# Eight weight slots in one ring instead of six, and the last sums, norm and stores by halves

## The chip, the cores and the metric

The kernel runs on one core of a Trainium2 chip. Its engines are TensorE (PE), VectorE (DVE), ScalarE (ACT), GpSimd (POOL) and SyncE (SP); each has an instruction queue of its own, and they meet at semaphores. In this kernel SP issues all transfers between HBM and the on-chip memory. The metric is the device time of one execution in microseconds; the time of a kernel is the median of its runs.

## The reference

One residual block over 256 tokens of width 1024, all in float32. A mixing part (a norm, one projection of 9488 columns, two recurrent branches, two output projections and a merge) comes first, and then a mixture of experts and a last norm:

```python
def _clamped_swiglu(gu):
    glu, lin = gu[..., ::2], gu[..., 1::2]
    glu = jnp.minimum(glu, SWIGLU_LIMIT)
    lin = jnp.clip(lin, -SWIGLU_LIMIT, SWIGLU_LIMIT)
    return glu * jax.nn.sigmoid(SWIGLU_ALPHA * glu) * (lin + 1.0)
...
    def expert_block(args):
        xblk, e = args
        gu = xblk @ w_gu[e] + b_gu[e]
        return _clamped_swiglu(gu) @ w_down[e] + b_down[e]
...
        x = x + _moe(h, router_w[l], router_b[l], w_gate_up[l], b_gate_up[l], w_down[l], b_down[l])
    return _rmsnorm(x, norm_final)
```

There are 32 experts, and each token goes to four. One expert has 8 MB of gate-and-up weights (1024 x 2048) and 4 MB of down weights (1024 x 1024); all 32 are 403 MB.

## The kernel before, in words

The mixing part is written out by hand for each engine, in a fixed order. Then comes the loop over the experts, which all run, whatever the router chose: each takes up to 64 of its tokens in one pass (a second pass follows only where an expert has more). Per expert PE multiplies the gathered tokens with the gate-and-up weights (L952), adds the biases as a product with a row of ones (L959), gathers tokens for a later expert (L935), adds the previous result to the sums of all tokens (`scatter`, L927), transposes the activations (L973) and multiplies with the down weights (L982). DVE does the clamping and copying between, ACT the sigmoid (L1319).

The weights of an expert come as six tiles of 2 MB, each 128 partitions x 4096 floats: four of gate and up, two of down. SP issues them in the order of use, with the two rows of biases (`biases`, 4 KB each) behind the fourth tile. Before, each of the six has a slot of its own: three in `ring`, three in `scr`, the two on-chip buffers that held weights and working data in the mixing part. A slot is filled again when PE has used it up: `gu_used` counts the used gate-and-up tiles and `dn_used` the down tiles, and SP waits for a count ahead of each transfer. The bias rows have one place, and the next ones wait for `brow_used`. SP works through its queue strictly in order, so whatever stands behind a wait is held up with it.

The first expert's six tiles are loaded during the end of the mixing part, as `ring` and `scr` become free: three at the time of the output projections, the others as the counts of finished projection pieces (`pj_ready`) release the panels of `ring`. The third buffer, `arena` (11 regions R[0] to R[10] of 2048 floats), holds the working tiles of the experts: router tables, gathered tokens, activations, bias rows.

Behind the loop PE adds the last expert's results (`scatter(..., last=True)`), two of four PSUM banks at a time; DVE adds them to `x` (L1801); ACT squares and sums each of the two token groups (L1328) and takes a root (L1330); DVE inverts it (L1805), writes the output (L1806), and SP stores it (L409). "Token group" is 128 tokens, one per partition.

In the lines below, `S(name)` is a semaphore and `col`, `par`, `small` are small constants and statistics.

Of the kernel before, what the change touches and what calls it, by code (L numbers as in the profile page):

```python
# [116 lines left out]
def hybrid_block(nc, A, slots=SLOTS):  # L117
    ctx = ExitStack()
    with ctx:
# [126 lines left out]
        h2T = W3[1]  # L246
        rt_w = R[3][:, 0:256].rearrange("p (k e) -> p k e", k=KT)
        rt_b = R[3][:, 256:288]
        tab = R[2][:, 0:34 * 4].rearrange("p (e w) -> p e w", e=34)
        lg, sel, gt, tmp32 = (R[2][:, 256 + 64 * n:320 + 64 * n].rearrange("p (c e) -> p c e", c=2) for n in range(4))  # L250
        top, topi = R[2][:, 512:528].rearrange("p (c e) -> p c e", c=2), R[2][:, 528:544].rearrange("p (c e) -> p c e", c=2)
        topf = R[2][:, 544:560].rearrange("p (c e) -> p c e", c=2)
        nmx, gsum, grec = R[2][:, 560:562], R[2][:, 562:564], R[2][:, 564:566]
        cur = R[2][:, 568:576].rearrange("p (q w) -> p q w", q=2)
        cnt = R[2][0:1, 576:608]
        cmax, cge, csum = R[2][0:1, 608:609], R[2][0:1, 610:618], R[2][0:1, 618:619]
        gT = R[2][0:32, 640:896]
        nfb = R[5][:, 0:1024]
        bdn = R[4][0:32, 0:1024]
        brow = R[5][0:1, 1024:2048], R[3][0:1, 1024:2048]  # L260
# [3 lines left out]
        PgT = R[6][:, 1024:1536].rearrange("p (q c t) -> p q c t", q=2, c=2)  # L264
        xgT = R[7].rearrange("p (q k s) -> p q k s", q=2, k=KT)
        ysb = R[10].rearrange("p (q n) -> p q n", q=2)
        glu, sgm = R[8][:, 0:512], R[8][:, 512:1024]
        lin, act_h = R[8][:, 1024:1536], R[8][:, 1536:2048]
        actT = R[9][:, 0:512].rearrange("p (c s) -> p c s", c=4)
# [32 lines left out]
        def _(sp):  # L302
# [49 lines left out]
            def down(it, e, h):  # L352
                sp.wait_ge(S("dn_used"), 2 * it + (h + 1))
                load(dn_slot(h).rearrange("p j c -> p (j c)"), w_dn[:, bass.ds(e, 1), h, :].rearrange("p e x -> p (e x)"), f"dn_in{h}")
# [17 lines left out]
            for h in range(2):  # L372
                down(0, 0, h)
# [1499 lines left out]
```

## Time and profile before

| | us |
|---|---|
| median of 3 runs | 1521.39 |
| lowest and highest | 1517.21, 1521.47 |
| profiled execution, own time | 1517.37 |
| its span from the first to the last instruction | 1515.6 |
| PE busy | 1433.0 (95%) |
| DVE busy | 514.3 (34%) |
| ACT busy | 302.0 (20%) |

The rows further down come from the profiled execution; their times count from its first instruction. An engine's busy time is the time in which it executed at least one instruction, so a busy engine need not be the one that sets the time. The 1.8 us between span and own time lie outside the instructions.

### The profile page before, as it was taken

The numbers are of one execution on the slowest core, as the hardware profiler recorded it, in microseconds if no ns is written. First come the engines' busy times: TensorE is split into PE (matmuls) and PEld (weight loads), VectorE is DVE, ScalarE is ACT, GpSimd is POOL, SyncE is SP. The second block draws the span as 40 slices with busy tenths as digits, with TensorE's granted clock in tenths as the row PEclk, the third lists the DMA queues.
The fourth block names the chain that finished last, engine by engine and source line by source line (L and its number), as shares of the span: only waits on it lengthen the run. The fifth ranks groups of instructions, "written<-read, shape, count | busy, mean of one in ns | idle before, by whom it ended". The sixth has DMA issues, their size and how long they took to land.

```text
span 1515.6 us, 22723 instructions
## 1 busy us (share of the span) xinstructions
PE 1433.0 (95%) x9692; PEld 817.4 (54%) x9692; DVE 514.3 (34%) x991; ACT 302.0 (20%) x482; POOL 176.2 (12%) x47
## 2 busy tenths in 40 slices
PE   9999999999998999999999999999999999999996
PEld 8999899988886873333333333333333333333332
DVE  3782417582806542321321312222222213122222
ACT  5765463431212320100100100010010001000001
POOL 4776530000002700000000000000000000000000
PEclk9999999999999999999999999999999999999999
DMA  7654420301028529999999999999999999999992
GB/s 242 192 166 140 139 84 3 111 3 56 3 86 327 190 114 381 427 427 427 428 427 428 428 428 427 427 428 428 429 427 428 427 428 428 428 427 428 427 428 116
DMA packets 78028, 461.82 MB, mean 305 GB/s; under 512 B 5425, under 2 KB 47921, under 8 KB 53266
## 3 DMA queue, kind: packets, MB, share of 16 engines
q1 hardware_dynamic: 77970, 460.95, 74.7%
q8 instruction: 48, 0.79, 0.2%
q14 instruction: 10, 0.08, 0.0%
HBM read 459.88 MB, written 1.05 MB: 304 GB/s over the span
## 4 chain that ended last, share of the span: by engine, by line
PE 45%; DMA 43%; DVE 9%; issue 1%; ACT 1%; POOL 0%; POOLq 0%; SPq 0%; DVEq 0%
DMA scr<-in_w_gate_up 43%; PE ps L952 12%; PE ps L643 6%; PE ps L459 4%; PE ps L460 4%; PE ps L461 4%; PE ps L982 3%; DVE scr L1505 2%; DVE scr L1507 2%; PE ps L959 1%; DVE scr L1586 1%; PE ps L486 1%; PE ps L927 1%; DVE scr L1502 1%; DVE arena L1776 0%
## 5 line engine op out<-in xcount | busy, mean ns | idle before, releaser
L952 PE MATMUL ps<-ring,arena 128*64 128x512 f32 x1536 | 344.1, 595 | 10.5 <-DMA ring<-in_w_gate_up 10.4
L952 PEld LDWEIGHTS ps<-ring,arena 128*64 128x64 f32 x1536 | 106.6, 137 | 231.1 <-issue 195.2
L982 PE MATMUL ps<-scr,arena 128*64 128x512 f32 x1024 | 226.8, 595 | 0.0
L1319 ACT ACTIVATE arena<-arena 128x512 f32<-128x512 f32 x32 | 20.2, 630 | 869.9 <-DVE arena L1770 869.9
L1770 DVE TENSOR_SCALAR arena<-ps 128x512 f32<-128x512 f32 x32 | 22.1, 692 | 442.5 <-PE ps L959 442.5
L982 PEld LDWEIGHTS ps<-scr,arena 128*64 128x64 f32 x1024 | 70.7, 137 | 152.2 <-issue 127.9
L952 PE MATMUL ps<-scr,arena 128*64 128x512 f32 x512 | 116.6, 597 | 31.3 <-DMA scr<-in_w_gate_up 31.3
L459 PE MATMUL ps<-scr_r 128*128 128x256 f32 x448 | 129.8, 290 | 0.9 <-DVE scr_r L1358 0.9
L1822 POOL TENSOR_TENSOR ring_r<-ring,scr_r 128x2048 fp32r<-128x2048 f32 x26 | 120.1, 4624 | 62.9 <-ACT scr_r L1039 62.8
L460 PE MATMUL ps<-scr_r 128*128 128x256 f32 x448 | 126.7, 283 | 0.0
L461 PE MATMUL ps<-scr_r,ring_r 128*128 128x256 f32 x448 | 126.6, 283 | 0.0
L1783 DVE COPY arena<-ps 64x512 f32<-64x512 f32 x64 | 44.1, 688 | 230.7 <-PE ps L982 230.3
L952 PEld LDWEIGHTS ps<-scr,arena 128*64 128x64 f32 x512 | 34.6, 136 | 112.2 <-issue 58.5
L459 PEld LDWEIGHTS ps<-scr_r 128*128 128x128 f32 x448 | 85.8, 191 | 4.5 <-issue 3.3
L643 PE MATMUL ps<-arena,ring 128*128 128x256 f32 x384 | 87.5, 386 | 0.0
L460 PEld LDWEIGHTS ps<-scr_r 128*128 128x128 f32 x448 | 85.8, 192 | 0.4 <-issue 0.2
L461 PEld LDWEIGHTS ps<-scr_r,ring_r 128*128 128x128 f32 x448 | 85.8, 192 | 0.0
L643 PEld LDWEIGHTS ps<-arena,ring 128*128 128x128 f32 x384 | 73.2, 193 | 10.8 <-issue 1.1
L935 PEld LDWEIGHTS ps<-arena 128*128 128x128 f32 x544 | 63.3, 191 | 27.1 <-issue 26.2
L927 PE MATMUL ps<-arena 128*128 128x512 f32 x136 | 69.2, 594 | 1.5 <-DVE arena L1783 1.5
L935 PE MATMUL ps<-arena 128*128 128x128 f32 x544 | 69.7, 281 | 0.1
L959 PE MATMUL ps<-arena,cst 1*64 1x512 f32 x256 | 61.8, 600 | 0.0
(370 smaller groups left out, 1601.5 us busy)
## 6 DMA issues: line engine op xcount, KB each, us to landing
ring<-in_w_gate_up SPq DMA_DIRECT2D x96, 2048.0 KB, 24.1
scr<-in_w_down SPq DMA_DIRECT2D x64, 2048.0 KB, 20.9
scr<-in_w_gate_up SPq DMA_DIRECT2D x32, 2048.0 KB, 25.9
ring<-in_w_in SPq DMA_DIRECT2D x37, 1024.0 KB, 5.3
ring<-in_proj_a SPq DMA_DIRECT2D x4, 1024.0 KB, 5.3
ring<-in_proj_b SPq DMA_DIRECT2D x2, 2048.0 KB, 8.5
ring<-in_w_out SPq DMA_DIRECT2D x2, 2048.0 KB, 11.5
cst<-in_consts SPq DMA_DIRECT2D x1, 1168.0 KB, 13.1
```

The costliest lines, as they stand in the source:

```text
L459: mm(out, wh, hTh[:, k, :], start=k == 0, stop=False)
L460: mm(out, wh, hTl[:, k, :], start=False, stop=False)
L461: ins = mm(out, wl, hTh[:, k, :], start=False, stop=k == KT - 1)
L643: ins = mm(ps[:, bank, T * (n // 2):T * (n // 2 + 1)], uw[f % 2][:, k, P * (n // 2):P * (n // 2 + 1)], src[:, k, :], start=k == 0, stop=k ...
L927: ins = mm(ps[:, bank, :], PgT[:, par_, c, :], ysb[:, par_, 512 * n:512 * (n + 1)], start=False, stop=last, skip_group_check=True)
L935: ins = mm(ps[:, 7, P * k:P * (k + 1)], H2[:, c, P * kk:P * (kk + 1)], Psel[:, c, :], start=c == 0, stop=c == NT - 1)
L952: ins = mm(ps[s, 4 + n % 2, :], xgT[:, par_, k, 64 * q:64 * q + 64], gu_slot(k // 2)[:, 2048 * (k % 2) + 512 * n:2048 * (k % 2) + 512 * (n ...
L959: ins = mm(ps[s, 4 + n % 2, :], cst[0:1, K_ONE:K_ONE + 64], brow[n // 2][:, 512 * (n % 2):512 * (n % 2 + 1)], start=False, stop=True, skip ...
L982: ins = mm(ps[64 * n:64 * n + 64, 6, :], actT[:, j, 64 * h:64 * h + 64], dn_slot(h)[:, j, 512 * n:512 * (n + 1)], start=h == 0 and j == 0, ...
L1505: V.copy_predicated(G[:, g, 0, :, :], keep[:, 0], ps[:, 4 + g, 0:T].rearrange("p (u t) -> p u t", u=4)).then_inc(S("t_kept"), 1)
L1783: ins = V.tensor_copy(ysb[64 * q:64 * q + 64, par_, 512 * n:512 * (n + 1)], ps[64 * n:64 * n + 64, 6, :])
L1822: Q.tensor_tensor(uw_r[n % 4], uw[n % 4], high[n % 3].bitcast(F32), ALU.subtract).then_inc(S("low_ready"), 1)
```

## The change

The eight 2 MB slots are now one ring: tile number 6 * expert + p (p from 0 to 5) goes to slot (6 * expert + p) mod 8, with one count of used tiles for all (`tiles_used`). The two new slots are in `arena`, where R[1], R[2], R[4] and R[5] are cleared of the experts' working tiles; these move to R[3], R[6], R[7], to `lora` and to `cst` columns that are no longer needed. The bias rows move to partitions 64 and 96 of `cst`. As the positions in the ring repeat after four experts, SP's loop has four experts in its body, and experts 1 to 3 stand ahead of it. Before the loop SP now issues two tiles of the second expert as well. At the end, sums, additions and the last norm's output go by 512 columns, the stores are four of 256 KB instead of two of 512 KB, and a root of ACT on a scratch value stands behind the loop.

```diff
-        def gu_slot(s):
-            return ring[:, s * 4096:(s + 1) * 4096] if s < 3 else scr[:, 0:4096]
-
-        def dn_slot(h):
-            return scr[:, (h + 1) * 4096:(h + 2) * 4096].rearrange("p (j c) -> p j c", j=4)
+        slot_at = ((ring, 4096), (ring, 0), (scr, 0), (scr, 4096), (scr, 8192), (ring, 8192), (arena, 8192), (arena, 2048))
+
+        def tile(w, p):
+
+            t = (6 * w + p) % 8
+            r, a = slot_at[t]
+            return S(f"slot_in{t}"), r[:, a:a + 4096], 16 * ((6 * w + p) // 8 + 1)
...
-            def gate_up(it, e, s):
-                sp.wait_ge(S("gu_used"), 4 * it + (s + 1))
-                load(gu_slot(s), w_gu[:, bass.ds(e, 1), 4096 * s:4096 * (s + 1)].rearrange("p e x -> p (e x)"), f"gu_in{s}")
+            def weights(it, e, w, p):
...
+                arrived, slot, _ = tile(w, p)
+                sp.wait_ge(S("tiles_used"), 6 * it + p + 1)
+                sp.dma_start(slot, src).then_inc(arrived, 16)
...
-            gate_up(0, 0, 3)
-            for h in range(2):
-                down(0, 0, h)
+            for p in (2, 3, 4):
+                weights(0, 0, 0, p)
...
             biases(0, 0)
-            gate_up(0, 0, 0)
+            weights(0, 0, 0, 1)
+            weights(1, 1, 1, 0)
             sp.wait_ge(S("pj_ready"), 12)
-            gate_up(0, 0, 2)
-
-            def expert(it, e):
-
-                for s in range(4):
-                    gate_up(it, e, s)
-                biases(it, e)
-                for h in range(2):
-                    down(it, e, h)
-
-            with sp.Fori(1, NE) as e:
-                expert(e, e)
+            weights(0, 0, 0, 5)
+            weights(1, 1, 1, 1)
+
+            def rest(it, e, w, p0=0):
+
+                for p in range(p0, 6):
+                    weights(it, e, w, p)
+                    if p == 3:
+                        biases(it, e)
+
+            rest(1, 1, 1, 2)
+            for w in (2, 3):
+                rest(w, w, w)
+            with sp.Fori(1, NE // 4) as i:
+                for w in range(4):
+                    rest(4 * i + w, 4 * i + w, w)
...
-            for name, v in (("gu_used", 4), ("dn_used", 2), ("brow_used", 1)):
+            for name, v in (("tiles_used", 8), ("brow_used", 1)):
                 pe.sem_inc(S(name), v)
...
-            for c in range(NT):
-                scatter(1, (2 * c, 2 * c + 1), last=True).then_inc(S("sum_ready"), 1)
+            for bank in range(2 * NT):
+                scatter(1, (bank,), last=True).then_inc(S("sum_ready"), 1)
...
+            af(small[:, 4:5], small[:, 4:5], ACT.Sqrt)
             for c in range(NT):
-                act.wait_ge(S("x2_ready"), c + 1)
+                act.wait_ge(S("x2_ready"), 2 * c + 2)
...
+                for n in range(2):
+                    d = slice(512 * n, 512 * (n + 1))
+                    V.scalar_tensor_tensor(out=R[7][:, D * c + 512 * n:D * c + 512 * (n + 1)], in0=x[:, c, d], scalar=small[:, 134 + c:135 + c], in1=nfb[:, d],
+                                           op0=ALU.mult, op1=ALU.mult).then_inc(S("y_ready"), 1)
```

On SP, from the first expert's late tiles to the first tiles of the second expert, the queue before reads (a tile is 128x4096; the branch is the start of the loop over the experts, of which only the first pass is shown):

```order
L304 DMA ring<-in_w_gate_up 128x4096 [waits gu_used]
L304 DMA ring<-in_w_gate_up 128x4096 [waits gu_used,pj_ready]
L399 UNCONDITIONAL_BRANCH
...
L304 ISA [waits gu_used]
L304 DMA scr<-in_w_gate_up 128x4096
L357 REGISTER_ALU
L304 ISA [waits brow_used]
L304 DMA arena<-in_b_gate_up 1x1024
...
L304 ISA [waits dn_used]
L304 DMA scr<-in_w_down 128x4096
```

and the same place in the changed kernel, ahead of its loop:

```order
L360 DMA ring<-in_w_gate_up 128x4096 [waits tiles_used]
L360 DMA arena<-in_w_gate_up 128x4096 [waits tiles_used]
L360 DMA ring<-in_w_down 128x4096 [waits tiles_used,pj_ready]
L360 DMA arena<-in_w_gate_up 128x4096 [waits tiles_used]
L360 DMA ring<-in_w_gate_up 128x4096 [waits tiles_used] x2
L308 DMA cst<-in_b_gate_up 1x1024 [waits brow_used]
L308 DMA cst<-in_b_gate_up 1x1024
L360 DMA scr<-in_w_down 128x4096 [waits tiles_used] x2
L360 DMA scr<-in_w_gate_up 128x4096 [waits tiles_used]
```

The second and fourth rows are the second expert's tiles 0 and 1, which before stood behind the branch; its tiles 2 and 3 (`x2`), biases and two down tiles follow in the same order as before, and the tile behind them is the third expert's.

On ACT, at the end of the program, the queue before reads (`x2_ready` comes from DVE's additions; the rows of the experts' loop stand ahead):

```order
L1319 ACT_TABLE_LOAD
L1319 ACTIVATE arena<-arena 128x512 [waits glu_ready]
...
L1328 ACTIVATE arena,small<-x 128x1024 [waits x2_ready]
L1330 ACT_TABLE_LOAD
L1330 ACTIVATE small<-small,cst 128x1 [waits act_step]
L1328 ACTIVATE arena,small<-x 128x1024 [waits x2_ready]
```

and now:

```order
L1333 ACT_TABLE_LOAD
L1333 ACTIVATE arena<-arena 128x512 [waits glu_ready]
...
L1340 ACT_TABLE_LOAD
L1340 ACTIVATE small<-small 128x1
L1343 ACTIVATE arena,small<-x 128x1024 [waits x2_ready]
L1345 ACTIVATE small<-small,cst 128x1 [waits act_step]
L1343 ACTIVATE arena,small<-x 128x1024 [waits x2_ready]
```

The load of the root's table has moved from behind the first square to ahead of it, where it waits for nothing but the loop.

## Rows read from the trace of the kernel before

**Rows 1.** The page's transfer rate in 40 equal slices of the span

```profile
GB/s 242 192 166 140 139 84 3 111 3 56 3 86 327 190 114 381 427 427 427 428 427 428 428 428 427 427 428 428 429 427 428 427 428 428 428 427 428 427 428 116
```

**Rows 2.** Table by stretches: us, busy PE, PEld, DVE, ACT, POOL, clock, DMA share, GB/s

```profile
550.00:565.00 15.00, 14.59 (x105) 11.92 (x104) 9.19 (x43) 3.12 (x5) 0.00 (x0) 1.00 0.01 2
...
570.00:575.00 5.00, 5.00 (x26) 1.73 (x24) 1.80 (x10) 0.00 (x0) 0.00 (x0) 1.00 0.85 316
...
590.00:595.00 5.00, 5.00 (x26) 1.71 (x24) 1.19 (x2) 0.00 (x0) 0.00 (x0) 1.00 0.87 293
595.00:1480.00 885.00, 833.28 (x3900) 300.69 (x3898) 200.56 (x391) 57.39 (x60) 0.00 (x0) 1.00 1.01 428
```

**Rows 3.** Timeline of PE: start, us, instruction, in brackets what it waited for

```profile
580.00 1.93 PE L959 MATMUL ps<-arena,cst 1*64 1x512 f32 x8
...
593.58 10.47 PE L952 MATMUL ps<-ring,arena 128*64 128x512 f32 x48
...
620.90 3.60 PE L952 MATMUL ps<-ring,arena 128*64 128x512 f32 x16
...
771.10 3.65 PE L952 MATMUL ps<-scr,arena 128*64 128x512 f32 x16 [1.27 <-DMA scr<-in_w_gate_up]
```

**Rows 4.** The chain that ended last, two experts late in the loop

```profile
1455.01 3.68 PE ps L952 x16
...
1458.84 25.86 DMA scr<-in_w_gate_up
...
1484.74 3.65 PE ps L952 x16
```

**Rows 5.** Timeline of PE, the last expert's third tile

```profile
1479.83 3.65 PE L952 MATMUL ps<-ring,arena 128*64 128x512 f32 x16 [0.72 <-DMA ring<-in_w_gate_up]
```

**Rows 6.** Timeline of SP's transfers; several in a row carry their count

```profile
529.00 0.35 SPq L304 DMA_DIRECT2D ring<-in_w_gate_up  x1
...
542.84 27.37 SPq L304 DMA_DIRECT2D ring<-in_w_gate_up  x2
...
569.86 7.29 SPq L304 DMA_DIRECT2D ring<-in_w_gate_up  x3
...
582.11 0.67 SPq L304 DMA_DIRECT2D arena<-in_b_gate_up  x2
590.50 3.79 SPq L304 DMA_DIRECT2D scr<-in_w_down  x2
```

**Rows 7.** Timeline of the end, on PE, DVE and ACT

```profile
1503.47 3.70 PE L927 MATMUL ps<-arena 128*128 128x512 f32 x8 [1.49 <-DVE arena L1783]
...
1505.50 1.23 DVE L1801 TENSOR_TENSOR x<-ps,x 128x1024 f32<-128x1024 f32 x1 [1.84 <-PE ps L927]
...
1509.61 0.17 DVE L1805 RECIPROCAL small<-small 128x1 f32<-128x1 f32 x1 [1.17 <-ACT small L1330]
1509.81 1.29 DVE L1806 SCALAR_TENSOR_TENSOR arena<-x,small,arena 128x1024 f32<-128x1024 f32 x1
...
1511.20 1.28 DVE L1806 SCALAR_TENSOR_TENSOR arena<-x,small,arena 128x1024 f32<-128x1024 f32 x1
...
1491.03 0.63 ACT L1319 ACTIVATE arena<-arena 128x512 f32<-128x512 f32 x1 [27.80 <-DVE arena L1770]
1506.75 1.06 ACT L1328 ACTIVATE arena<-x 128x1024 f32<-128x1024 f32 x1 [15.10 <-DVE x L1801]
1507.72 0.19 ACT L1328 ACTIVATION_READ_ACCUMULATOR arena<-x 128x1 f32 x1
1507.92 1.28 ACT L1330 ACT_TABLE_LOAD   x1
1509.22 0.29 ACT L1330 ACTIVATE small<-small,cst 128x1 f32<-128x1 f32 x1
```

**Rows 8.** Groups by line: DVE adding 512 columns; busy time, mean ns of one

```profile
L1679 DVE TENSOR_TENSOR x<-ps,x 128x512 f32<-128x512 f32 x4 | 2.7, 675 | 0.0
```

**Rows 9.** Transfers by line: count, KB each, median us from issue to landing

```profile
out<-arena SPq DMA_DIRECT2D x2, 512.0 KB, 2.7
```

More of the change, by code:

```diff
@@ new lines, in hybrid_block @@
+        tab = TB[:, 0:34 * 4].rearrange("p (e w) -> p e w", e=34)
+        lg, sel, gt, tmp32 = (TB[:, 256 + 64 * n:320 + 64 * n].rearrange("p (c e) -> p c e", c=2) for n in range(4))
+        top, topi = TB[:, 512:528].rearrange("p (c e) -> p c e", c=2), TB[:, 528:544].rearrange("p (c e) -> p c e", c=2)
+        topf = TB[:, 544:560].rearrange("p (c e) -> p c e", c=2)
+        nmx, gsum, grec = TB[:, 560:562], TB[:, 562:564], TB[:, 564:566]
+        cur = TB[:, 568:576].rearrange("p (q w) -> p q w", q=2)
@@ L381, in _ @@
             load(nfk, A["norm_ffn"].rearrange("l (p k) -> p (l k)", k=KT), "rt_in")
-            gate_up(0, 0, 1)
+            weights(0, 0, 0, 0)
             sp.wait_ge(S("pj_ready"), 10)
@@ L404, in _ @@
                 with sp.Fori(1, n) as b:
-                    with sp.Fori(0, NE) as e:
-                        expert(NE * b + e, e)
-            for c in range(NT):
-                sp.wait_ge(S("y_ready"), c + 1)
-                load(A["out"].rearrange("b (c p) d -> p (b c) d", p=P)[:, c, :], R[1][:, D * c:D * (c + 1)], "out_done")
-            sp.wait_ge(S("out_done"), 16 * NT)
+                    with sp.Fori(0, NE // 4) as i:
+                        for w in range(4):
+                            rest(NE * b + 4 * i + w, 4 * i + w, w)
+            for q in range(2 * NT):
+                sp.wait_ge(S("y_ready"), q + 1)
+                c, d = q // 2, slice(512 * (q % 2), 512 * (q % 2) + 512)
+                load(A["out"].rearrange("b (c p) d -> p (b c) d", p=P)[:, c, d], R[7][:, 512 * q:512 * (q + 1)], "out_done")
+            sp.wait_ge(S("out_done"), 16 * 2 * NT)
         @block.tensor
@@ L1001, in _ @@
                     for w in range(4):
-                        expert(NE * b + 4 * i + w, NE // 2 * b + 2 * i + w // 2, w // 2, w % 2)
+                        expert(NE * b + 4 * i + w, NE // 4 * b + i, w, NE // 2 * b + 2 * i + w // 2, w // 2, w % 2)
             pe.wait_ge(S("y_copied"), NE * n + 1)
-            for c in range(NT):
-                scatter(1, (2 * c, 2 * c + 1), last=True).then_inc(S("sum_ready"), 1)
+            for bank in range(2 * NT):
+                scatter(1, (bank,), last=True).then_inc(S("sum_ready"), 1)
         @block.scalar
@@ L1796, in _ @@
                 dve.wait_ge(S("pass_done"), b + 1)
[L1799 to L1801 removed]
+            for q in range(2 * NT):
+                dve.wait_ge(S("sum_ready"), q + 1)
+                o = x[:, q // 2, 512 * (q % 2):512 * (q % 2) + 512]
+                V.tensor_tensor(o, ps[:, q, :], o, ALU.add).then_inc(S("x2_ready"), 1)
             dve.wait_ge(S("moe_rows_in"), 32)
```

64 lines of the change are left out of this document (29 added, 35 removed).

## The prediction

> **What bounds the kernel now.** I read the page's forty slices first. From slice 16 to slice 39 the transfer rate stands at 427 to 429 GB/s without a dip [rows 1]; that is the expert loop. The table by stretches says the same with finer edges: 428 GB/s and a DMA share of 1.01 from 595 to 1480 us, while PE is busy 833 of 885 us [rows 2]. So the loop runs at the rate of the weights' transfers, and PE has a little room.
>
> How much room, the PE rows tell. While its weights are there beforehand, PE starts an expert every 620.90 - 593.58 = 27.3 us; the first time that it stands still for a tile is at 771.10, in the eighth expert [rows 3]. In the steady part the chain of waits shows expert after expert starting on its fourth tile at 1455.01 and 1484.74: 29.73 us [rows 4]. That chain reads like a loop of one slot (25.86 us from issue to landing, 3.7 us of use), and a reader could think that another slot would shorten it. The order of arrival says otherwise: PE starts the third tile at 1479.83 and the fourth at 1484.74 [rows 4, 5], each the moment it lands, so 4.91 us apart. Six tiles of 4.91 are 29.46 of the 29.73; 0.27 remain for the two bias rows. The 25.86 us are five tiles in a queue, not the latency of one. I therefore treat the transfers as one server that never rests in the loop. Its end can move only if it starts with fewer tiles left, if it rests less, or if what comes after it gets shorter.
>
> Where does it rest? From 550 to 565 it moves 2 GB/s; data flow again about 571.3 (316 of 428 GB/s in 570 to 575 is 3.7 of 5 us); and between 590 and 595 it rests once more (293 of 428: 1.6 us), then never again before 1480 [rows 2]. The queue of SP shows why. The last tile of the first expert is issued at 542.84; then all six slots are full until PE frees the first, and SP issues again at 569.86. The four gate-and-up tiles of the second expert go out as slots come free; its first down tile is issued only at 590.50, when PE has used the first expert's first down tile [rows 6].
>
> **The change, step by step.** *Two tiles more ahead of the loop.* SP now issues the second expert's tile 0 right behind the first expert's tile 1 (529.00 before), and its tile 1 behind the wait that releases the tile at 542.84 [rows 6]. Their slots lie in the arena, which is free by those points. Nothing that is needed early stands behind them: the tile that they share the queue with, the first expert's last, is used 50 us later. They take 2 x 4.91 = 9.8 us; even with that last tile, all three fit into the 28 us from 542.84 to 571.3, so they cost nothing.
>
> *What SP does next.* From the first freed slot on it issues (1,2) and (1,3) (expert, tile) where before it issued (1,0) and (1,1), at about 570 and 573. Data flow from 571.3 to 581.1. Then come the biases of expert 1, and SP goes in order: they wait until PE has added the first expert's biases, which begins at 580.00 and takes 1.93; SP issued them at 582.11, for 0.67 us [rows 3, 6]. Behind them wait (1,4) and (1,5), whose slots were free at about 576.8, when SP issued the third of the three [rows 6], and 580. So (1,4) goes out at about 582.8. The server rests from 581.1 until then plus its start-up, some 3.7 us, where before it rested 1.6. Of the 9.8 us gained, about 2.1 are given back here.
>
> The same comes out without the tile price, and this is the number that I use. In both kernels (1,4), before called the first down tile, is issued into an empty queue, and every tile behind it is the same in the same order. It goes out at 582.8 instead of 590.50. If the queue never runs dry afterwards, everything behind it moves forward by **7.7 us**.
>
> *Does it run dry?* Right after the biases the queue holds (1,4), (1,5); (2,0) follows when the first expert's first down tile has been used, at 590.50 [rows 6], before those two are through (584.8 + 9.8 = 594.6). The tightest place is the next wait for biases: PE's period puts it at 582.1 + 27.3 = 609.4, so (2,4) starts to flow near 612.2, and the server is busy until 584.8 + 6 x 4.91 = 614.3. Two us are left, and because PE is 2.1 us quicker per expert than the server (27.3 against 29.46), the margin grows by that each time. Once PE waits for tiles, at that point five tiles lie in the queue. So: no further rest, and 29.73 us per expert as before.
>
> *PE, DVE and ACT in the loop* execute the same instructions on other addresses. I price the moved scratch tiles at nothing, since PE has 29.73 - 27.3 = 2.4 us of cover in each expert; without that cover a bias matmul twice as long would cost 1.9 per expert. The bias rows land in partitions 64 and 96 instead of 0; I price this at nothing too (see the rivals).
>
> *The end.* The last fourth tile still starts a chain that the change leaves alone until the last sums, at 1503.47. From there the rows give [rows 7]: PE's four banks take 3.70 in all; before, DVE adds 1024 columns at 1505.50 (1.23), ACT squares (1.06 and 0.19), loads its table for 1.28, takes the root (0.29), DVE inverts (0.17) and writes two token groups (1.29 and 1.28), until 1512.48. Now the table is loaded behind the loop: ACT's last sigmoid starts at 1491.03 and it has nothing to do until 1506 [rows 7], so the load is hidden; uncovered it costs its 1.28. With it gone, the path goes through the second group: the fourth bank is ready at 1503.47 + 3.70 = 1507.2, the addition of 512 columns takes 0.68 [rows 8], to 1507.9; square 1.06 + 0.19, root 0.29, to 1509.5; inversion and its wait 0.3, to 1509.8; two halves at 0.65 to 0.69, to **1511.1 or 1511.2**. That is 1.3 to 1.4 earlier. The last store is 256 KB instead of 512, which landed after 2.7 us [rows 9]; at 428 GB/s half of it is 0.6, so 0 to 0.6 less; I take 0.3, since part of it may hide behind the store before. Together **1.6** (1.3 to 2.0).
>
> The Trainium skill, "ScalarE: Activation LUTs", in "Step-by-step: what each stage is for", puts a table load at about 2.7 us with the drain. The row's 1.28 is what this chain contains; by the page's figure the tail would gain up to 1.4 more, and the sum would be 10.7.
>
> **Sum.** 7.7 + 1.6 = 9.3 us. The profiled execution took 1517.37 us, so 1508.1 for one like it. The four executions shown stand at two levels, 1517.2 and 1517.4, 1521.4 and 1521.5, and the median is on the upper. Not knowing which level the next median finds, I take their mean, 1519.4, and get **1510.1 us**. About 0.3%, 4.6 us, is what a measurement of this kernel can tell from no change.
>
> **The rivals.** *The biases' wait costs more* (0.17). If SP's wait for the biases empties the queue again in experts 2 and 3, each costs up to 3.7 us, and the gain falls to 2 to 6. For it: the margin at (2,4) is only 2 us. Against it: the start-up from issue to flow, on which the margin depends, is some 2 us: issued at 590.50, flowing again at 571.3 + 4 x 4.91 + 1.6 = 592.5. Two more such rests and the result is 1517.5, within 0.3%; one, and it is 1513.8.
>
> *The biases stop loading one engine* (0.05). The 0.27 us per expert is what two packets cost if the same DMA engine carries both. If the new partitions spread them over two engines, half goes: 0.14 x 31 = 4.2 us more, 1505.9. The Trainium skill, "DMA: Bandwidth & Descriptors", in "Why a DMA increments its semaphore by 16 and not by 1", says that a one-row transfer from SP uses the lowest-numbered engine, wherever it lands. By that rule this rival gains nothing.
>
> *The slot loop was the limit* (0.02). If the 29.73 us came from latency, eight slots would bring the period down to PE's 27.3 for the some 24 experts that wait: 24 x 2.4 = 58 us, 1452. The steady 428 GB/s speak against it.
>
> *Slower: the arena takes tiles more slowly* (0.06). Two of eight tiles now go to columns next to those that DVE, ACT and PE read and write; ring and scr were for weights alone. If such a tile took 0.2 us longer (5.11), 182 / 4 of them would cost 9.1 and cancel the gain; at 0.4 us the kernel stands near 1519.4 + 8.9 = 1528. No row shows a weight tile written there. The Trainium skill, "SBUF — State Buffer", in "SBUF: two separate sides", says that transfers and engines have separate ports and cannot slow each other. By that rule this rival falls away.
>
> **Chances.** My forecast has 0.70. Faster: 0.70, the bias and slot rivals 0.07, and 0.03 of the first rival: 0.80. Within 0.3%: 0.14 of the first rival. Slower: 0.06. The forecast alone, with its tail bounds and both levels, spans 1507.5 to 1512.4. The range reaches down to the bias rival from the lower level (1517.3 - 13.5 = 1503.8) and up to the first rival with one and a half further rests from the upper level (1521.4 - 9.3 + 5.5, about 1517.5).
>
> **What the changed profile should show.** Three of the second expert's rows tell the story: SP issues two gate-and-up tiles near 570 and 573, then biases at 582.1 and a down tile at once behind them; 5 us slices show a rest of 3 to 4 us near 581 to 585 and none later; the rate stays at 428 GB/s and the period at 29.73. The last expert's fourth tile starts near 1477.0 instead of 1484.74. The table load stands right behind the last sigmoid, and from the last sums to the last store's end it takes about 1.6 us less. I am wrong if the rest near 609 to 612 is there, if the period differs from 29.73 by more than 0.05, or if the tiles in the arena are spaced otherwise than 4.91.

## The result and the profile after

| | before | after |
|---|---|---|
| median, us (19 runs each) | 1521.42 | 1515.54 |
| lowest and highest | 1517.21, 1524.0 | 1511.53, 1518.18 |
| ratio to before, 95% interval | | 0.9963 [0.9956, 0.997] |
| profiled execution, own time | 1517.37 | 1515.04 |
| its span | 1515.6 | 1513.2 |

The kernel is 5.6 us faster (4.6 to 6.7 by the interval, 0.30% to 0.44%), a little over half of the 9.3 us of the forecast's sum. The two profiled executions differ by 2.3 us only, because the one of before was quick at its start, in a part that the change leaves alone. In the trace of before, SP's row of its 28 loads of `w_in` (start, us that SP spent on them, transfer, count) is

```profile
54.45 315.02 SPq L304 DMA_DIRECT2D ring<-in_w_in  x28
```

and the same loads of after start at 58.53, the first row below. So the two traces are compared from the first expert's bias product on, 580.00 before [rows 3] and 583.93 after.

SP's transfers of after, in the same columns:

```profile
58.53 314.96 SPq L308 DMA_DIRECT2D ring<-in_w_in  x28
...
573.22 4.28 SPq L360 DMA_DIRECT2D ring<-in_w_gate_up  x2
585.90 0.54 SPq L308 DMA_DIRECT2D cst<-in_b_gate_up  x2
586.50 0.83 SPq L360 DMA_DIRECT2D scr<-in_w_down  x2
```

The second expert's first down tile now goes out at 586.50, directly behind the biases. Counted from the bias product that is 586.50 - 583.93 = 2.57 us, where it was 590.50 - 580.00 = 10.50 [rows 3, 6]: 7.93 us earlier. The forecast said 7.7.

Five-microsecond stretches of after and one long one (us, busy PE, PEld, DVE, ACT, POOL, clock, DMA share, GB/s):

```profile
580.00:585.00 5.00, 5.00 (x26) 1.59 (x24) 0.00 (x0) 0.00 (x0) 0.00 (x0) 1.00 0.88 356
585.00:590.00 5.00, 4.55 (x28) 2.77 (x24) 3.70 (x6) 1.91 (x2) 0.00 (x0) 1.00 0.57 188
590.00:595.00 5.00, 5.00 (x24) 1.55 (x24) 0.54 (x1) 0.00 (x0) 0.00 (x0) 1.00 0.99 426
...
605.00:610.00 5.00, 5.00 (x26) 1.62 (x24) 0.00 (x0) 0.00 (x0) 0.00 (x0) 1.00 0.99 423
610.00:615.00 5.00, 5.00 (x32) 2.51 (x29) 1.63 (x3) 0.93 (x2) 0.00 (x0) 1.00 0.99 423
650.00:1470.00 820.00, 773.05 (x3620) 280.85 (x3618) 187.00 (x364) 53.56 (x56) 0.00 (x0) 1.00 1.01 427
```

The rest is there and has the forecast length: against 428 GB/s, 356 is a rest of 0.84 us and 188 one of 2.80, together 3.64 (forecast 3.7). At 605 to 615, where the first rival put another one, the rate is 423. From 650 to 1470 it is 427: as far as this figure tells, the queue stays full.

PE's rows of after (start, us, instruction, in brackets what it waited for):

```profile
583.93 1.93 PE L972 MATMUL ps<-cst 1*64 1x512 f32 x8
...
857.14 3.65 PE L965 MATMUL ps<-arena 128*64 128x512 f32 x16 [0.31 <-DMA arena<-in_w_gate_up]
...
1330.20 3.65 PE L965 MATMUL ps<-arena 128*64 128x512 f32 x16 [0.35 <-DMA arena<-in_w_gate_up]
1335.10 3.65 PE L965 MATMUL ps<-arena 128*64 128x512 f32 x16 [1.25 <-DMA arena<-in_w_gate_up]
...
1424.68 3.65 PE L965 MATMUL ps<-ring,arena 128*64 128x512 f32 x16 [1.25 <-DMA ring<-in_w_gate_up]
...
1484.42 3.65 PE L965 MATMUL ps<-ring,arena 128*64 128x512 f32 x16 [1.25 <-DMA ring<-in_w_gate_up]
```

PE waits for its first tile at 857.14 instead of 771.10 [rows 3], so the tiles do lie ready for longer. Two neighbouring tiles in the arena come 1335.10 - 1330.20 = 4.90 us apart: the arena takes a tile as fast as the other buffers did. But the loop's period is no longer that of [rows 4]. The last two rows are the fourth tiles of the last expert and of the one two before it: (1484.42 - 1424.68) / 2 = **29.87 us**. Read in the same way, before has (1484.74 - 1425.26) / 2 = 29.74, with this row of PE beside the one at 1484.74 [rows 4]:

```profile
1425.26 3.65 PE L952 MATMUL ps<-scr,arena 128*64 128x512 f32 x16 [1.25 <-DMA scr<-in_w_gate_up]
```

The last fourth tile comes 1484.42 - 583.93 = 900.49 us behind the first bias product, where it came 1484.74 - 580.00 = 904.74 behind: 4.25 us gained out of the 7.93.

The end of after, on ACT, PE, DVE and SP, as it answers to [rows 7]:

```profile
1490.71 0.63 ACT L1333 ACTIVATE arena<-arena 128x512 f32<-128x512 f32 x1 [27.93 <-DVE arena L1785]
1491.36 1.28 ACT L1340 ACT_TABLE_LOAD   x1
...
1506.90 0.69 DVE L1817 TENSOR_TENSOR x<-ps,x 128x512 f32<-128x512 f32 x1 [0.17 <-PE ps L939]
...
1507.62 1.06 ACT L1343 ACTIVATE arena<-x 128x1024 f32<-128x1024 f32 x1 [0.24 <-DVE x L1817]
...
1509.33 1.42 DVE L1824 SCALAR_TENSOR_TENSOR arena<-x,small,cst 128x512 f32<-128x512 f32 x2
```

The table load stands directly behind the last sigmoid. From the last fourth tile to the end of DVE's last write it takes 1509.33 + 1.42 - 1484.42 = 26.33 us; before, 1511.20 + 1.28 - 1484.74 = 27.74 [rows 4, 7]: 1.41 less. From there to the end of the span (the last store) it takes 1513.2 - 1510.75 = 2.45 against 1515.6 - 1512.48 = 3.12: 0.67 less. Together 2.08.

So the traces give 7.93 at the start, 2.08 at the end, and something in the loop takes 7.93 - 4.25 = 3.68 us back.

### The profile page after: what moved, and what is told of

Its sections match the earlier page's. It is cut to its first block, busy times and chain, and to the rows that moved or that the text cites. A ratio compares the mean times of both kernels' runs of the same rounds, so it can differ in the third digit from the quotient of the medians.

```text
span 1513.2 us, 22620 instructions
## 1 busy us (share of the span) xinstructions
PE 1433.8 (95%) x9692; PEld 820.8 (54%) x9692; DVE 515.8 (34%) x995; ACT 302.3 (20%) x483; POOL 176.1 (12%) x47
## 2 busy tenths in 40 slices
DMA packets 78319, 461.84 MB, mean 305 GB/s; under 512 B 5457, under 2 KB 47953, under 8 KB 53554
## 4 chain that ended last, share of the span: by engine, by line
PE 60%; DMA 26%; DVE 11%; issue 2%; ACT 0%; POOL 0%; POOLq 0%; SPq 0%; DVEq 0%
DMA ring<-in_w_gate_up 25%; PE ps L965 17%; PE ps L996 10%; PE ps L655 6%; PE ps L471 4%; PE ps L472 4%; PE ps L473 4%; PE ps L972 3%; DVE scr L1520 2%; DVE scr L1522 2%; DVE arena L1791 1%; PE ps L939 1%; DVE arena L1788 1%; DVE arena L1786 1%; PE ps L986 1%
## 5 line engine op out<-in xcount | busy, mean ns | idle before, releaser
L965 PE MATMUL ps<-ring,arena 128*64 128x512 f32 x768 | 174.1, 596 | 17.5 <-DMA ring<-in_w_gate_up 17.5
L965 PE MATMUL ps<-scr,arena 128*64 128x512 f32 x768 | 171.6, 594 | 12.7 <-DMA scr<-in_w_gate_up 12.7
L965 PEld LDWEIGHTS ps<-scr,arena 128*64 128x64 f32 x768 | 54.5, 137 | 126.5 <-issue 98.1
L965 PE MATMUL ps<-arena 128*64 128x512 f32 x512 | 114.2, 594 | 8.3 <-DMA arena<-in_w_gate_up 8.3
L965 PEld LDWEIGHTS ps<-ring,arena 128*64 128x64 f32 x768 | 52.3, 137 | 125.7 <-issue 94.1
L996 PE MATMUL ps<-scr,lora 128*64 128x512 f32 x384 | 85.9, 596 | 0.0
L996 PE MATMUL ps<-ring,lora 128*64 128x512 f32 x384 | 85.5, 594 | 0.0
L965 PEld LDWEIGHTS ps<-arena 128*64 128x64 f32 x512 | 35.8, 137 | 84.8 <-issue 65.4
```

Source lines behind the costliest of these rows:

```text
L965: ins = mm(ps[s, 4 + n % 2, :], xgT[:, par_, k, 64 * q:64 * q + 64], slot[:, 2048 * (k % 2) + 512 * n:2048 * (k % 2) + 512 * (n + 1)], sta ...
L996: ins = mm(ps[64 * n:64 * n + 64, 6, :], actT[:, j, 64 * h:64 * h + 64], slot[:, 1024 * j + 512 * n:1024 * j + 512 * (n + 1)], start=h == ...
```

## The experiments

What takes back 3.7 us, 0.13 in each expert? Three things in the loop are new: the bias rows land in partitions 64 and 96 instead of 0; the weights go around a ring of eight slots in another order; two of the slots lie in the arena. The theory after the result was the bias rows' place, the rivals the ring and the arena. A second question stood behind it: do the biases cost by their number of transfers or by their bytes, and can the cost be taken away?

For each run three numbers are read in the same way: the period (half the time between the last expert's fourth tile and that of two experts earlier), the loop (from the first bias product to the last expert's fourth tile), and the timed median with its ratio to the kernel before on the same chip. The loop measure leaves out what the start of an execution adds by chance.

| | period | loop | median | ratio |
|---|---|---|---|---|
| before | 29.74 | 904.74 | | |
| after | 29.87 | 900.49 | 1515.54 | 0.9963 [0.9956, 0.997] |
| e1: rows in partition 0 | 29.74 | 896.71 | 1511.3 | 0.9926 [0.9913, 0.9939] |
| e4: before, rows in 64 and 96 | 29.865 | 908.46 | 1525.92 | 1.0022 [1.0012, 1.0032] |
| e5: before, new end | 29.74 | 904.51 | 1519.31 | 0.9983 [0.9972, 0.9994] |
| e7: biases behind downs | 29.885 | 898.38 | 1515.15 | 0.9952 [0.9939, 0.9965] |
| e2: rows in partition 32 | 29.74 | 896.94 | 1512.16, one run | |
| e2b: rows in partition 64 | 29.88 | 900.75 | 1518.8, one run | |
| e3: biases loaded once only | 29.415 | 887.40 | 1500.28, one run | |
| e9: all biases ahead, picked | 29.41 | 887.67 | 1503.1 | 0.9881 [0.9864, 0.9897] |
| e10: rows in 16 pieces, 64 | 29.845 | 901.18 | 1517.33 | 0.9968 [0.9958, 0.9978] |
| e8: e1 and e7 together | 29.74 | 894.50 | 1509.81 | 0.9929 [0.9916, 0.9943] |
| e11: one transfer, partition 0 | 29.73 | 896.79 | 1512.45, one run | |
| e11b: one transfer, partition 64 | 29.865 | 900.25 | 1517.22, one run | |

**e1: the bias rows back in partition 0, everything else as in the changed kernel.**

```diff
-        brow_at = (64, 96)
-        brow = [cst[a:a + 1, K_M4 + P:K_M4 + P + 1024] for a in brow_at]
+        brow_at = (0, 0)
+        brow = [R[9][a:a + 1, 1024 * n:1024 * (n + 1)] for n, a in enumerate(brow_at)]
```

> The changed kernel, with nothing altered but the place of the two bias rows: partition 0 of a free arena region instead of partitions 64 and 96 of cst. In the changed kernel the steady period per expert is 29.86 us (fourth tiles of the last experts at 1305.22, 1364.97, 1424.68, 1484.42), against 29.73 before. Theory R: the new rows make the two bias transfers dearer; then the period here is back at 29.73, the time from the second expert's biases on falls by 30 x 0.13 = 4 us, and the ratio to before goes from 0.996 to about 0.994. Theory A: the ring of eight, with two slots in the arena, makes it; then the period stays at 29.86 and the time at that of the changed kernel.

PE's timeline of e1, the first bias product and the fourth tiles of the last expert and of the one two before:

```profile
585.70 1.93 PE L972 MATMUL ps<-arena,cst 1*64 1x512 f32 x8
...
1422.93 3.65 PE L965 MATMUL ps<-ring,arena 128*64 128x512 f32 x16 [1.26 <-DMA ring<-in_w_gate_up]
...
1482.41 3.65 PE L965 MATMUL ps<-ring,arena 128*64 128x512 f32 x16 [1.25 <-DMA ring<-in_w_gate_up]
```

The period is (1482.41 - 1422.93) / 2 = 29.74, that of before. Ring and arena are still there, so neither takes the time. The loop is 900.49 - 896.71 = 3.78 us shorter than after, and the timed ratio says the same: 0.9926 (the expectation had 0.994), with an interval that does not touch that of after.

**e4: the kernel before, with nothing changed but the bias rows' place.**

```diff
-        brow = R[5][0:1, 1024:2048], R[3][0:1, 1024:2048]
+        brow_at = (64, 96)
+        brow = [cst[a:a + 1, K_M4 + P:K_M4 + P + 1024] for a in brow_at]
...
-                    ins = mm(ps[s, 4 + n % 2, :], cst[0:1, K_ONE:K_ONE + 64], brow[n // 2][:, 512 * (n % 2):512 * (n % 2 + 1)],
+                    ins = mm(ps[s, 4 + n % 2, :], cst[brow_at[n // 2]:brow_at[n // 2] + 1, K_ONE:K_ONE + 64], brow[n // 2][:, 512 * (n % 2):512 * (n % 2 + 1)],
```

> The kernel before, with its six slots, and only the bias rows moved to partitions 64 and 96 of cst. Theory R: the period rises from 29.73 to 29.86 and the kernel is 3 to 4 us slower than before (ratio 1.002 to 1.003; the first seven experts are paced by PE, but the transfers run through them as well). Theory A: period 29.73, same time.

PE's timeline of e4, the same three places:

```profile
585.32 1.93 PE L960 MATMUL ps<-cst 1*64 1x512 f32 x8
...
1434.05 3.65 PE L953 MATMUL ps<-scr,arena 128*64 128x512 f32 x16 [1.26 <-DMA scr<-in_w_gate_up]
...
1493.78 3.65 PE L953 MATMUL ps<-scr,arena 128*64 128x512 f32 x16 [1.25 <-DMA scr<-in_w_gate_up]
```

The old six slots with the rows in the new place have the slow period, (1493.78 - 1434.05) / 2 = 29.865, and the loop is 908.46 - 904.74 = 3.72 us longer. Timed, the ratio is 1.0022: 3.3 us slower than before. The bias product itself takes 1.93 us in either place, so PE is not what became slower. e1 and e4 together show the cause from both sides.

**e5: the kernel before, with only the end of the change** (sums, additions, output and stores by 512 columns, the root on a scratch value behind the loop).

```diff
-            for c in range(NT):
-                scatter(1, (2 * c, 2 * c + 1), last=True).then_inc(S("sum_ready"), 1)
+            for bank in range(2 * NT):
+                scatter(1, (bank,), last=True).then_inc(S("sum_ready"), 1)
...
+            af(small[:, 4:5], small[:, 4:5], ACT.Sqrt)
...
+            for q in range(2 * NT):
+                sp.wait_ge(S("y_ready"), q + 1)
```

> The kernel before with the end of the change alone: sums, additions, norm and stores by 512 columns, the root's table loaded behind the loop. From the start of the last fourth tile's products to the end the kernel before takes 30.9 us and the changed one 28.8. Theory: the end is a part for itself and gives 2.1 us here too (ratio 0.9986, period 29.73). Rival: part of it came from the ring (a bound of PE's last loads), and less than 1 us is left here.

PE's timeline of e5, the same three places:

```profile
584.27 1.93 PE L960 MATMUL ps<-arena,cst 1*64 1x512 f32 x8
...
1429.30 3.65 PE L953 MATMUL ps<-scr,arena 128*64 128x512 f32 x16 [1.26 <-DMA scr<-in_w_gate_up]
...
1488.78 3.65 PE L953 MATMUL ps<-scr,arena 128*64 128x512 f32 x16 [1.25 <-DMA scr<-in_w_gate_up]
```

The span is 1517.6, so from the last row to its end there are 28.82 us, against 1515.6 - 1484.74 = 30.86 before: 2.04 less, with the loop left as it was (904.51 against 904.74). Timed it is 2.6 us faster (0.9 to 4.3). The end's part of the gain is real, and it is all there without the ring.

**e7: the second expert's biases behind its two down tiles.** This asks what the rest of 3.6 us costs: in the changed kernel the down tiles stand behind SP's wait for the biases.

```diff
-            rest(1, 1, 1, 2)
+            for p in range(2, 6):
+                weights(1, 1, 1, p)
+            biases(1, 1)
```

> The changed kernel, with the second expert's biases issued behind its two down tiles instead of ahead of them; nothing else moves. Theory: the rest of the transfers of 3.6 us (580 to 590 in 5 us slices) is the wait of SP for the first expert's biases; then the down tiles go out near 577 and 580 after the loop's start offset, the rest falls to about 1.6 us (before the third expert's first tile, whose slot is freed at 590), and the last fourth tile starts 2.0 to 2.1 us earlier. Rival: the rest comes from something else in the start of the loop (start-up of a transfer into an empty queue), and stays above 3 us.

SP's transfers in e7, and PE's first bias product and last fourth tile:

```profile
577.48 4.28 SPq L360 DMA_DIRECT2D ring<-in_w_gate_up  x2
584.86 3.76 SPq L360 DMA_DIRECT2D scr<-in_w_down  x2
590.16 0.54 SPq L308 DMA_DIRECT2D cst<-in_b_gate_up  x2
...
588.19 1.93 PE L974 MATMUL ps<-cst 1*64 1x512 f32 x8
...
1486.57 3.65 PE L967 MATMUL ps<-ring,arena 128*64 128x512 f32 x16 [1.25 <-DMA ring<-in_w_gate_up]
```

The first down tile goes out 588.19 - 584.86 = 3.33 us ahead of the first bias product (at 588.19 in this run) instead of 2.57 behind it. The loop shortens by 900.49 - 898.38 = 2.11, as was expected, and no more; timed it can't be told from after, as the ratio's interval overlaps. The next tile in the queue needs the slot of the first expert's first down tile, which PE has not used earlier than before; part of the rest only moves there.

**e2 and e2b: both rows in partition 32, and both in partition 64.** Is it the two different partitions, or where they are? The edit is that of e1 with `(32, 32)` and with `(64, 64)`.

```diff
-        brow_at = (64, 96)
+        brow_at = (32, 32)
```

> The changed kernel with both bias rows in partition 32. Partition 0 gave a period of 29.74 us, partitions 64 and 96 gave 29.86. Theory P: the carrying engine writes more slowly into the far half of the partitions (64 and up), and partition 32 is as good as 0: 29.74. Rival Q: partition 0 alone is cheap: 29.86.

> The changed kernel with both bias rows in partition 64. Theory P: 29.86, as with 64 and 96. Rival S: what costs is that the two rows lie in two partitions instead of one; then 29.74 here.

PE's timeline of e2, the two fourth tiles:

```profile
1422.08 3.65 PE L965 MATMUL ps<-ring,arena 128*64 128x512 f32 x16 [1.25 <-DMA ring<-in_w_gate_up]
...
1481.56 3.65 PE L965 MATMUL ps<-ring,arena 128*64 128x512 f32 x16 [1.25 <-DMA ring<-in_w_gate_up]
```

and of e2b:

```profile
1428.43 3.65 PE L965 MATMUL ps<-ring,arena 128*64 128x512 f32 x16 [1.25 <-DMA ring<-in_w_gate_up]
...
1488.19 3.65 PE L965 MATMUL ps<-ring,arena 128*64 128x512 f32 x16 [1.24 <-DMA ring<-in_w_gate_up]
```

29.74 in partition 32, 29.88 in partition 64. It is not that the place is no longer partition 0, and not that there are two of them: one partition in the upper half costs what 64 and 96 cost.

**e3: no bias loads in the loop.** How much do the biases cost in all? All experts get the first one's biases here, so this kernel leaves out those of 31 experts and its output is not the reference's; it only prices their loads.

```diff
                     weights(it, e, w, p)
-                    if p == 3:
-                        biases(it, e)
...
-                pe.wait_ge(S("brow_in"), 32 * it + 32)
+                pe.wait_ge(S("brow_in"), 32)
```

> The changed kernel with the biases loaded for the first expert alone (every expert adds that one's; 62 of 64 small transfers are left out). Theory: the bias transfers are all that stands between six tiles of 4.91 and the period; it falls from 29.86 to 29.46, and as SP has nothing to wait for between the tiles, the rest at the start falls to 1.6 us too: the last fourth tile starts 31 x 0.40 + 2.1 = 14 us earlier in the loop's own time. Rival: the period holds another cost (issue, slots); then it stays above 29.6.

PE's timeline of e3, the first bias product and the two fourth tiles:

```profile
582.26 1.93 PE L970 MATMUL ps<-cst 1*64 1x512 f32 x8
...
1410.83 3.65 PE L963 MATMUL ps<-ring,arena 128*64 128x512 f32 x16 [1.25 <-DMA ring<-in_w_gate_up]
...
1469.66 3.65 PE L963 MATMUL ps<-ring,arena 128*64 128x512 f32 x16 [1.24 <-DMA ring<-in_w_gate_up]
```

The period without biases is 29.415, which is six tiles of 4.90 (the expectation had 29.46). So 8 KB of biases cost 29.74 - 29.41 = 0.33 us per expert in partition 0 or 32 and 29.87 - 29.41 = 0.46 in the upper half, beside 12 MB that take 29.4. In the loop they cost 900.49 - 887.40 = 13.1 us. About 2.1 of these are the rest at the start, as e7 prices it; the 11.0 that remain are less than 29 x 0.46 = 13.3, for a reason that the packets show below.

**e9: all biases loaded once, ahead of the loop.** The 32 rows (256 KB) go to 32 partitions in one transfer. In each expert DVE copies a column of the identity matrix, that of the expert, over 64 columns (`pick`), and PE's product with it selects the row, in place of the product with ones. All the work of the reference is done.

```diff
+        brow, pick = R[9][0:NE, :], R[8][0:NE, 0:64]
...
-            biases(0, 0)
+            load(brow, b_gu, "brow_in")
...
+                V.tensor_copy(pick, cst[0:NE, bass.ds(K_ID + e, 1)].broadcast_to([NE, 64])).then_inc(S("pick_ready"), 1)
...
-                    ins = mm(ps[s, 4 + n % 2, :], cst[brow_at[n // 2]:brow_at[n // 2] + 1, K_ONE:K_ONE + 64], brow[n // 2][:, 512 * (n % 2):512 * (n % 2 + 1)],
+                    ins = mm(ps[s, 4 + n % 2, :], pick, brow[:, 512 * n:512 * (n + 1)],
```

> A version that could beat both: the biases of all experts are loaded once ahead of the loop (32 partitions x 2048 floats, a free arena region), and PE picks an expert's row by a product with a column of the identity spread over 64 columns (written by DVE per expert) instead of a row of ones. Theory: period 29.46, no bias transfers, rest 1.6 us; 14 us less than the changed kernel, about 1501 us, ratio to before 0.987. Rival: the product over 32 partitions or the extra DVE copy lengthens PE's chain; then the gain is below 10 us.

PE's timeline of e9, the first bias product and the two fourth tiles:

```profile
584.15 1.93 PE L965 MATMUL ps<-arena 32*64 32x512 f32 x8
...
1413.00 3.65 PE L957 MATMUL ps<-ring,arena 128*64 128x512 f32 x16 [1.26 <-DMA ring<-in_w_gate_up]
...
1471.82 3.65 PE L957 MATMUL ps<-ring,arena 128*64 128x512 f32 x16 [1.26 <-DMA ring<-in_w_gate_up]
```

and one of DVE's copies:

```profile
1461.07 0.17 DVE L1769 COPY arena<-cst 32x64 f32 x1
```

The period is 29.41, as without biases; the product over 32 partitions takes the 1.93 us of the product over one, and the copy 0.17. At 1503.1 us (0.9881) this version beats both kernels: 18 us faster than before (15.7 to 20.7) and 12.8 us shorter than after in the loop.

**e10: each row as 16 pieces.** If a row is slow because one of the sixteen engines carries it all, cut it: 16 pieces of 64 floats, with gaps between them, still in partition 64.

```diff
+        brow = [R[9][64:65, :].rearrange("p (a n c) -> p n a c", a=16, n=2)[:, n] for n in range(2)]
...
-                    load(brow[n], b_gu[bass.ds(e, 1), 1024 * n:1024 * (n + 1)], "brow_in")
+                    load(brow[n], b_gu[bass.ds(e, 1), 1024 * n:1024 * (n + 1)].rearrange("p (a c) -> p a c", a=16), "brow_in")
```

> The changed kernel with both bias rows in partition 64 (period 29.88 us as one piece each), but each row as 16 pieces of 64 floats with a gap behind each, so that no single DMA engine need carry the row. Theory: the 0.46 us per expert above six tiles (29.41 without biases) is time of one engine, while the others wait; spread over 16 engines it falls to 0.1 or less, period 29.42 to 29.5, and the kernel is some 12 us faster than the changed one (ratio 0.988). Rival: the cost is in the transfer as such (issue, completion) or in the far partitions' port, and stays near 29.8 or rises with the number of pieces.

The page's line of packets of e10, and SP's bias transfer:

```profile
DMA packets 80239, 461.84 MB, mean 305 GB/s; under 512 B 7441, under 2 KB 49937, under 8 KB 55474
...
587.52 1.15 SPq L308 DMA_DIRECT2D arena<-in_b_gate_up  x2
```

The same line of the changed kernel:

```profile
DMA packets 78319, 461.84 MB, mean 305 GB/s; under 512 B 5457, under 2 KB 47953, under 8 KB 53554
```

The cut was made: 80239 - 78319 = 1920 packets more, 30 for each of the 64 rows (15 more pieces of data, and as many more that are not data). The gain did not come: the period is 29.845, the ratio 0.9968, that of after. SP also spends 1.15 us on the two rows instead of 0.54. The expectation fell; what became of the spread, the packets show below.

**e8: e1 and e7 together.** Do the place and the order add up?

```diff
-        brow_at = (64, 96)
+        brow_at = (0, 0)
...
-            rest(1, 1, 1, 2)
+            for p in range(2, 6):
+                weights(1, 1, 1, p)
+            biases(1, 1)
```

> The changed kernel with both repairs: bias rows in partition 0 and the second expert's biases behind its down tiles. Theory: the two add up; period 29.74, the last fourth tile 904.7 - 7.9 - 2.1 = 894.7 us or a little less after the first expert's bias products, time 6 us below the changed kernel, ratio to before 0.991 to 0.992. Rival: the order's gain is eaten by a second rest later; then the ratio is that of the rows alone, 0.9926.

PE's timeline of e8, the first bias product and the last fourth tile:

```profile
584.42 1.93 PE L974 MATMUL ps<-arena,cst 1*64 1x512 f32 x8
...
1478.92 3.65 PE L967 MATMUL ps<-ring,arena 128*64 128x512 f32 x16 [1.25 <-DMA ring<-in_w_gate_up]
```

The loop is 1478.92 - 584.42 = 894.50, 6.0 us below after, where the two alone give 3.78 + 2.11 = 5.9. They add up in the trace. The timed ratio, 0.9929, lies nearer to the rival's 0.9926 than to the theory's 0.991 to 0.992, and its interval can't tell it from e1's.

**e11 and e11b: both rows as one transfer of 8 KB,** into partition 0 and into partition 64. Half as many transfers, the same bytes.

```diff
-                for n in range(2):
-                    load(brow[n], b_gu[bass.ds(e, 1), 1024 * n:1024 * (n + 1)], "brow_in")
+                load(R[9][0:0 + 1, :], b_gu[bass.ds(e, 1), :], "brow_in")
```

In e11b the destination is `R[9][64:64 + 1, :]`.

> The changed kernel with both bias rows of an expert in partition 0 and loaded by one transfer of 8 KB instead of two of 4 KB. Six tiles without biases take 29.41 us, with two transfers into partition 0 29.74. Theory T: each transfer costs 0.16 us as such; then the period is 29.58 here. Rival B: the cost goes by bytes on one engine; then it stays at 29.74.

> The same with both rows in partition 64, where two transfers give 29.88. Theory T with a dearer transfer into the far half: 29.41 + 0.23 = 29.64. Rival B, slower writing there per byte: 29.88. Rival C: a part of the cost of the far half goes by bytes: 29.64 to 29.88, with a larger difference to partition 0 than half of 0.13.

PE's timeline of e11, the two fourth tiles:

```profile
1422.06 3.65 PE L964 MATMUL ps<-ring,arena 128*64 128x512 f32 x16 [1.24 <-DMA ring<-in_w_gate_up]
...
1481.52 3.65 PE L964 MATMUL ps<-ring,arena 128*64 128x512 f32 x16 [1.26 <-DMA ring<-in_w_gate_up]
```

and of e11b:

```profile
1426.61 3.65 PE L964 MATMUL ps<-ring,arena 128*64 128x512 f32 x16 [1.26 <-DMA ring<-in_w_gate_up]
...
1486.34 3.65 PE L964 MATMUL ps<-ring,arena 128*64 128x512 f32 x16 [1.25 <-DMA ring<-in_w_gate_up]
```

29.73 and 29.865: each the same as with two transfers of 4 KB in its place. The cost goes by bytes, not by transfers, and the place makes the same difference again.

**The packets of these runs.** The traces also keep every DMA packet by itself: its start, duration and bytes. A weight tile is 128 packets of 16 KB. Laid end to end, each starting as another ends, the packets in the middle of the loop form sixteen streams without gaps.

- A bias row is one packet of 4 KB in one of the streams. It takes 0.159 or 0.166 us in before, e1 and e2 as in after, e2b and e4. So the row itself is written as fast into partition 64 or 96 as into 0 or 32, and e2's theory of slower writing falls, though its period was right. Two rows are 0.325 us, the 0.33 of the lower half.
- The other 0.13 us lies in the weights. From 1000 to 1400 us no 16 KB packet of before, e1, e2, e3 and e11 takes more than 0.63 us. In after, e2b, e4 and e11b the one that follows the rows in their stream takes 0.72 to 0.77 us instead of 0.61, and in another stream one or two that run at that time take up to 0.91.
- In e10 each of the sixteen streams carries one piece of each row, in 0.018 us. The spread worked, but the weight packets of one stream get longer, by 0.44 us per expert in sum, and the price is the old one.
- The other streams do not wait. In before, fifteen of them end their weights by 1486.5 us and one at 1494.4. In after fourteen end by 1483.9, one at 1488.8 and one at 1494.1. In e3, without the rows, all end between 1476.7 and 1479.0. So the stream with the rows falls behind in each expert, and PE's tile is complete only when that stream has brought its share.

The last point also tells why the rate showed nothing: 12.59 MB in 29.87 us would be 421.5 GB/s, and 427 were moved from 650 to 1470. And it fits e3's 11.0 us: without rows the slowest of all the streams sets the end, and they lie 2.3 us apart.

## Why the prediction was wrong, step by step

**The step that failed** is the term that was set to zero: "The bias rows land in partitions 64 and 96 instead of 0; I price this at nothing too", and with it "29.73 us per expert as before". It measured 0.13 us per expert: a period of 29.87 instead of 29.74. Between the second expert's first down tile and the last fourth tile lie the biases of 29 experts, so 29 x 0.13 = 3.8 us; the loop gave back 3.68, e1 wins 3.78 and e4 loses 3.72. The text had said itself that a period off by more than 0.05 would make it wrong. The reason given beside it for the moved tiles, 2.4 us of cover on PE in each expert, holds for what PE does with the rows: the product takes 1.93 us in either place. It does not hold for their transfers, which lie in the queue that sets the end and have no cover at all. In the packets the 0.13 is a weight packet held up behind the rows, in the stream that ends last. The only rival on them, that they would load two engines and become cheaper, had the sign wrong; that one carrier brings both rows, as it had it for before, agrees with the packets.

**The bound** was read rightly. The transfers set the loop's time; e3 shows six tiles at 4.90 in a period of 29.41, and what is added to the stream that ends last is added to the period. "One server" was too coarse: there are sixteen streams, and the rows load one of them, while the rate of all stays up. The 0.27 us that the prediction left for two rows measured 0.33. One reading in the prediction was off by a slice: the sixteenth still has 381 GB/s, and the level begins with the seventeenth [rows 1].

**The issue at the start**: forecast 7.7, measured 7.93. Rows, order and rest (3.64 of the forecast 3.7) are as told, and e7 shows that the rest is what the biases' wait costs.

**The first rival**, more rests, did not happen: 423 GB/s at 605 to 615. One such rest would have given 1513.8 and two 1517.5; the measured time lies between them and comes from something else, so the median alone would have pointed to the wrong rival. That it lies inside the stated range is luck: the room there was made for this rival.

**The arena** takes its tiles 4.90 us apart, so the rival that ends slower falls. By the rule that stood beside it (the Trainium skill, "SBUF — State Buffer", in "SBUF: two separate sides") transfers and engines do not slow each other; the 4.90 us agree. **The slot loop** was not the limit: eight slots did not shorten the period.

**The end**: forecast 1.6 with bounds 1.3 and 2.0, measured 2.08 and, alone in e5, 2.04. The work was sized rightly (1.41 against 1.3 to 1.4); the store gave 0.67 instead of 0.3, just above the 0.6 of half a store's bytes. The larger sum of 10.7 that stood beside the forecast did not come: the table load takes 1.28 us again, now at 1491.36, and the work ahead of the store became 1.41 shorter.

**The level**: the forecast subtracted from 1519.4, the mean of what looked like two levels in four executions. Nineteen runs of before spread over 1517.2 to 1524.0, with their median at 1521.42; 2.0 us of the miss are this. With the corrected terms the sum is 7.93 - 3.68 + 2.08 = 6.3 us, inside the 4.6 to 6.7 that were timed.

**What stays open** is why a row in the upper half holds up weight packets and one in the lower half does not. By its packets a row moves at 4 KB in 0.159 us, 25.8 GB/s, close to a sixteenth of 428 (26.8); that is the price in either half, and the 0.13 comes on top.

The Trainium skill, "DMA: Bandwidth & Descriptors", in "Why a DMA increments its semaphore by 16 and not by 1", has a transfer from SP that runs on k engines use the lowest-numbered k; a row, one packet here, would be on the first. Its section "The descriptor swizzle" has that engine's share of a 128-partition tile go to partitions 0 to 3 and 32 to 35, and the Trainium skill, "SBUF — State Buffer", in "Door 1: The DMA port swizzle (why `[64,N]` ≈ `[32,N]`)", puts these eight behind one port and 64 to 67 with 96 to 99 behind another. The runs group the partitions in the same way: 0 with 32 (29.74), 64 with 64 and 96 (29.87). By these pages a row in partition 64 is carried by one engine through a port that another engine's share of the weights uses at the same time, and e10's sixteen pieces all pass that one port. The packets agree so far: a second stream is held up where the rows lie in the upper half, and in e10 one stream alone. But the records name no engine and no port, so the port remains an argument and not a finding; a row in partition 4 would test it and was not run. Why the carrying stream's own next packet is late stays open too.

## What to carry to other kernels

Where one queue of transfers sets the end, even a small transfer in it can be on the path. A one-row load goes through one of sixteen streams: price it by its bytes at a sixteenth of the queue's rate, and take the row's place on the chip as part of its price. The rate of the whole queue does not show it; the period and the stream that ends last do. Cover on the engine that uses the data says nothing about the transfer that brings it. Small rows that every pass needs were best brought once, ahead of the loop, and selected on the chip: 32 x 8 KB and the wait for their place cost 13 us in the loop and nothing that shows ahead of it.

## What the runs showed of the hardware that was not expected

- A transfer to one partition, in a queue that is full, costs 0.33 us per 8 KB into partition 0 or 32 and 0.46 into partition 64 or 64 and 96 (periods 29.74, 29.87, and 29.41 without any), in two kernels with different slots (before and e4, e1 and after). The row's own packets take the same time in either place; in the upper half, some packets of weights beside them take up to 0.91 us instead of 0.61.
- It goes by bytes: one transfer of 8 KB costs what two of 4 KB cost (29.73 and 29.865). Cutting a row into 16 pieces of 256 B within one partition saves almost nothing (29.845 against 29.865 to 29.88), though each of the sixteen streams carries a piece, and doubles SP's time for it (1.15 against 0.54 us).
- The sixteen streams do not wait for one another: the one with the rows ended its weights 7.9 us behind the next in before (1494.4 against 1486.5), while the queue as a whole kept 428 GB/s.
- A product over 32 partitions took as long as one over a single partition, 1.93 us for eight of 64 x 512 in float32.
